# Re-ordering the last embedding and several small sets of products in a two-layer trunk

**Profiler page.** The page is one execution under the profiler, slowest core; times in us unless marked ns, Lnnn a source line. Parts: engine busy times, 40 slices in busy tenths (PEclk is TensorE's granted clock), DMA queues, the critical chain, the costliest instruction groups (busy, mean ns, idle before and its releaser), DMA issues.

```text
span 1611.8 us, 19831 instructions
## 1 busy us (share of the span) xinstructions
PE 1586.8 (98%) x7587; PEld 1308.3 (81%) x7587; DVE 1288.2 (80%) x1522; ACT 1008.9 (63%) x1309; POOL 50.1 (3%) x80
## 2 busy tenths in 40 slices
PE   9999999999999999999899999999999999999996
PEld 8887888888888887887788888888888888888875
DVE  5786888555566776887599999999999999999994
ACT  5655434544455556534587777777777777777774
POOL 3100000100000100000000000000000000000000
PEclk9999999999999999999799999999999999999998
DMA  8444445555555445343699999999999999999980
GB/s 297 147 131 157 149 139 189 183 188 184 198 170 185 147 133 182 131 157 111 231 358 367 368 366 367 368 366 367 370 364 368 364 369 366 361 369 360 367 292 27
DMA packets 292483, 415.48 MB, mean 258 GB/s; under 512 B 15986, under 2 KB 221604, under 8 KB 292388
## 3 DMA queue, kind: packets, MB, share of 16 engines
q1 hardware_dynamic: 289440, 407.69, 75.0%
q0 software_dynamic: 1296, 4.72, 0.7%
q10 hardware_dynamic: 1652, 1.80, 0.3%
HBM read 412.05 MB, written 2.10 MB: 257 GB/s over the span
## 4 chain that ended last, share of the span: by engine, by line
PE 91%; DVE 6%; issue 1%; ACT 1%; POOL 0%; DMA 0%; ACTq 0%; POOLq 0%; DVEq 0%
PE ps L1425 27%; PE ps L1427 27%; PE ps L1426 27%; DVE wlo L892 3%; PE ps L1647 2%; PE ps L1851 1%; PE ps L1520 1%; PE ps L1482 1%; PE ps L1530 1%; DVE alo L892 1%; ACT whi L542 1%; DVE arena L1159 0%; PE ps L1625 0%; DVE arena L1154 0%; PE ps L1834 0%
## 5 line engine op out<-in xcount | busy, mean ns | idle before, releaser
L892 DVE TENSOR_TENSOR wlo<-arena,whi 128x1024 fp32r<-128x1024 f32 x774 | 911.4, 1220 | 134.5 <-ACT whi L542 121.0
L542 ACT ACTIVATE whi<-arena 128x1024 fp32r<-128x1024 f32 x774 | 773.8, 1052 | 155.6 <-PE ps L1427 147.1
L1425 PE MATMUL ps<-whi,ahi 128*128 128x512 f32 (+1 forms) x2040 | 814.1, 399 | 0.2
L1427 PE MATMUL ps<-wlo,ahi 128*128 128x512 f32 (+1 forms) x2040 | 796.5, 390 | 0.0
L1426 PE MATMUL ps<-whi,alo 128*128 128x512 f32 (+1 forms) x2040 | 794.9, 390 | 0.0
L1427 PEld LDWEIGHTS ps<-wlo,ahi 128*128 128x128 f32 x2040 | 383.3, 188 | 81.5
L1425 PEld LDWEIGHTS ps<-whi,ahi 128*128 128x128 f32 x2040 | 383.7, 188 | 79.0 <-issue 5.0
L1426 PEld LDWEIGHTS ps<-whi,alo 128*128 128x128 f32 x2040 | 384.3, 188 | 74.3 <-issue 0.5
L892 DVE TENSOR_TENSOR alo<-ps,ahi 128x256 fp32r<-128x256 f32 (+3 forms) x144 | 79.1, 557 | 41.5 <-ACT ahi L542 40.2
L672 ACT ACTIVATE ahi<-ps 128x256 fp32r<-128x256 f32 x88 | 33.8, 384 | 84.9 <-PE ps L1851 84.9
L542 ACT ACTIVATE ahi<-ps 128x512 fp32r<-128x512 f32 (+3 forms) x64 | 39.4, 623 | 73.2 <-PE ps L1745 28.9
(11 more groups left out here) (215 smaller groups left out, 797.9 us busy)
## 6 DMA issues: line engine op xcount, KB each, us to landing
arena<-in_moe_wg SPq DMA_DIRECT2D x176, 512.0 KB, 7.1
arena<-in_moe_wu SPq DMA_DIRECT2D x176, 512.0 KB, 8.9
arena<-in_moe_wd SPq DMA_DIRECT2D x176, 512.0 KB, 8.4
arena<-in_w_in SPq DMA_DIRECT2D x112, 512.0 KB, 4.5
arena<-in_w_branch SPq DMA_DIRECT2D x24, 512.0 KB, 4.3
arena<-in_dense_wg SPq DMA_DIRECT2D x22, 512.0 KB, 4.0
arena<-in_dense_wu SPq DMA_DIRECT2D x22, 512.0 KB, 5.0
arena<-in_dense_wd SPq DMA_DIRECT2D x22, 512.0 KB, 4.1
```

Source lines behind the costliest of these rows:

```text
L542: return nc.scalar.activation(dst, src, ACT.Copy)
L892: return V.tensor_tensor(dst, src, hi.bitcast(f32), ALU.subtract)
L1425: TE.matmul(o, ahi[:, sa], whi[:, sw], start=start, stop=False)
L1427: return TE.matmul(o, ahi[:, sa], wlo[:, sw], start=False, stop=stop)
```

**Starting point.**

- time, median of 3 runs: 1614.55 us (1613.32 to 1615.06)
- the profiled execution, its own time: 1613.53 us
- its span in the trace: 1611.8 us
- busy share of the span: TensorE 98%, VectorE 80%, ScalarE 63%, GpSimd 3%
- L1425, L1426, L1427 on the chain that ended last: 27% each
- first weight product starts: 11.40 us
- granted TensorE clock, mean of the span: 0.991

**Reference program.**

```python
for i in range(DEPTH):                      # two layers, 256 tokens, 1024 channels
    z = rmsnorm(h, norm_mix[i]) @ w_in[i]   # split among three mixers and the gates
    a, b, c = hgrn2(...), sparse_attention(...), stick_breaking(...)
    h = h + merge(gates, a, b, c) @ w_out[i]
    v = rmsnorm(h, norm_ffn[i])
    h = h + (swiglu(v) if i == 0 else moe_swiglu(v))       # top 2 of 8 experts
    ple_g = sigmoid(rmsnorm(h, norm_ple[i]) @ ple_gate[i])
    h = h + ple_g * (p[i] @ ple_proj[i])                   # the embedding
return rmsnorm(h, norm_final)
```

**Patch.**

- Last embedding: both halves of the projection come ahead of turning h; the gate's second half is formed for tile 0 through both of its granules and then for tile 1; the final norm, its scaling and the stores go tile by tile, and tile 1's scaling is shared by ScalarE and VectorE. The factor sqrt(1024) moves from the norm into the product with the gain row.
- Opening: x is loaded in two halves of channels around the first granule; only the first half is turned ahead of the first products, the second after granule 0; the gains are turned in two sets; the filler transposes (`keep_busy`) ahead of the first product go from 24 to 8.
- Router: 14 filler transposes after the router's products and 10 after the positions.
- HGRN2 levels: only the columns that the level keeps are multiplied (64 for 128) and copied.
- Heads: even and odd heads (rows 0 to 63 and 64 to 127 of the array) alternate, where before all even heads came first; the stick-breaking outputs are grouped by pairs.

```diff
-            for t in range(NT):
-                sp.dma_start(h[:, t * D:(t + 1) * D], x[0, t * P:(t + 1) * P, :]).then_inc(x_landed, 16)
             for n in range(M0):
+                if n < 2:
+                    for t in range(NT):
+                        o = t * D + 512 * n
+                        sp.dma_start(h[:, o:o + 512], x[0, t * P:(t + 1) * P, 512 * n:512 * n + 512]).then_inc(x_half[n], 16)
...
+                before_last = 2 * 3 * DEPTH
+                for t in range(NT):
+                    pool.wait_ge(squares, before_last + t + 1)
+                    link(pool.tensor_scalar(ss[:, t:t + 1], last_ss[:, t:t + 1], 1.0, D * EPS, ALU.mult, ALU.add))
+                for t in range(NT):
+                    pool.wait_ge(squares, before_last + NT + t + 1)
+                    link(pool.tensor_tensor(ss[:, t:t + 1], ss[:, t:t + 1], last_ss[:, 2 + t:3 + t], ALU.add))
+                    pool.tensor_tensor(rstd(3 * DEPTH, t), ss[:, t:t + 1], neg_half[:, 0:1], ALU.pow).then_inc(rstd_ready, 1)
...
                     for half in range(2):
-                        if half == 1:
-                            gate_of(layer, 1)
                         for t in range(NT):
+                            if half == 1:
+                                act.wait_ge(*((gate_tile0, 1) if t == 0 else (gemm_done, first + 5)))
+                                nc.scalar.activation(wk(T + 1024 + t * 512, 512), bank(GATE[1] + t), ACT.Sigmoid,
+                                                     scale=rstd(3 * layer + 2, t)).then_inc(ple_gate_ready, 1)
                             act.wait_ge(h_last, 2 * half + t + 1)
                             nc.scalar.activation(squares_out[:, (2 * half + t) * 512:(2 * half + t + 1) * 512],
                                                  h[:, t * D + half * 512:t * D + half * 512 + 512], ACT.Square,
                                                  accum_out=last_ss[:, 2 * half + t:2 * half + t + 1]).then_inc(squares, 1)
-            act.wait_ge(rstd_ready, 3 * DEPTH + 1)
+            act.wait_ge(rstd_ready, 3 * DEPTH + 2)
             act.wait_ge(u_ready, 4)
-            nc.scalar.activation(u_nat(1), u_nat(1), ACT.Copy, scale=rstd(3 * DEPTH, 1)).then_inc(out_scaled[1], 1)
...
-                    acc = wk(HACC, 1024).rearrange("p (a t) -> p a t", t=P)
-                    V.copy_predicated(acc, masks[:, level * P:(level + 1) * P].unsqueeze(1).broadcast_to([P, 8, P]),
-                                      bank(4 if level % 2 == 0 else 6, 1024).rearrange("p (a t) -> p a t", t=P))\
-                        .then_inc(dve_step, 1)
+                    keep = masks[:, level * P:(level + 1) * P]
+                    if level == 0:
+                        V.copy_predicated(wk(HACC, 1024).rearrange("p (a t) -> p a t", t=P),
+                                          keep.unsqueeze(1).broadcast_to([P, 8, P]),
+                                          bank(4, 1024).rearrange("p (a t) -> p a t", t=P)).then_inc(dve_step, 1)
+                    else:
+                        m = 1 << (level - 1)
+                        b = 64 // m
+                        acc = wk(HACC, 1024).rearrange("p (a b two m) -> p a b two m", a=8, two=2, m=m)[:, :, :, 1, :]
+                        V.copy_predicated(acc, blocks(keep, m)[:, :, 1, :].unsqueeze(1).broadcast_to([P, 8, b, m]),
+                                          bank(4 if level % 2 == 0 else 6).rearrange("p (a b m) -> p a b m", a=8, m=m))\
+                            .then_inc(dve_step, 1)
...
+                    dve.wait_ge(gain_row_landed, 32)
                     for half in range(2):
                         for t in range(NT):
                             gated(half, t).then_inc(h_last, 1)
-                        dve.wait_ge(gain_row_landed, 32)
-                        dve.wait_ge(h_last, 2 * half + 2)
-                        for t in range(NT):
+                            dve.wait_ge(h_last, 2 * half + t + 1)
                             o = slice(half * 512, half * 512 + 512)
-                            V.tensor_tensor(u_nat(t)[:, o], h[:, t * D + half * 512:t * D + half * 512 + 512], gain_row[:, o],
-                                            ALU.mult).then_inc(u_ready, 1)
+                            V.scalar_tensor_tensor(out=u_nat(t)[:, o], in0=h[:, t * D + half * 512:t * D + half * 512 + 512],
+                                                   scalar=float(D ** 0.5), in1=gain_row[:, o], op0=ALU.mult, op1=ALU.mult)\
+                                .then_inc(u_ready, 1)
                     dve.wait_ge(u_ready, 4)
             dve.wait_ge(rstd_ready, 3 * DEPTH + 1)
             V.tensor_scalar(u_nat(0), u_nat(0), rstd(3 * DEPTH, 0), None, ALU.mult).then_inc(out_scaled[0], 1)
+            dve.wait_ge(rstd_ready, 3 * DEPTH + 2)
+            V.tensor_scalar(u_nat(1)[:, 0:512], u_nat(1)[:, 0:512], rstd(3 * DEPTH, 1), None, ALU.mult).then_inc(out_scaled[1], 1)
...
-                for k, i in sorted((head_place(i, len(heads)), i) for i in heads):
+                placed = [(head_place(i, len(heads)), i) for i in heads]
+                for k, i in sorted(placed) if one_bank else placed:
...
-                    for n in range(SB_H):
-                        o = bank(4, SEQ, (n // 2) * SEQ)[head_rows(n)]
-                        v = [zs(3, t)[:, n * DH:(n + 1) * DH] for t in range(NT)]
-                        TE.matmul(o[:, 0:P], v[0], wk(K1 + head_place(n, 8) * P, P), start=True, stop=True)
-                        at1 = (QT if n < 4 else KT) + head_place(n, 4) * SEQ
-                        TE.matmul(o[:, P:SEQ], v[0], wk(at1, P), start=True, stop=False)
-                        last = TE.matmul(o[:, P:SEQ], v[1], wk(at1 + P, P), start=False, stop=True)
+                    for pair in range(SB_H // 2):
+                        two = []
+                        for n in (2 * pair, 2 * pair + 1):
+                            at1 = (QT if n < 4 else KT) + head_place(n, 4) * SEQ
+                            two.append((bank(4, SEQ, pair * SEQ)[head_rows(n)],
+                                        [zs(3, t)[:, n * DH:(n + 1) * DH] for t in range(NT)],
+                                        wk(K1 + head_place(n, 8) * P, P), at1))
+                        for o, v, w0, at1 in two:
+                            TE.matmul(o[:, 0:P], v[0], w0, start=True, stop=True)
+                        for o, v, w0, at1 in two:
+                            TE.matmul(o[:, P:SEQ], v[0], wk(at1, P), start=True, stop=False)
+                        for o, v, w0, at1 in two:
+                            last = TE.matmul(o[:, P:SEQ], v[1], wk(at1 + P, P), start=False, stop=True)
...
+                    m = 1 << level
                     for k in range(8):
                         xs = wk(HX[level % 2] + k * P, P)
-                        last = TE.matmul(bank(6 if level % 2 == 0 else 4, P, k * P), xs, xs, start=True, stop=True)
+                        last = TE.matmul(bank(6 if level % 2 == 0 else 4, 64, k * 64).rearrange("p (b m) -> p b m", m=m), xs,
+                                         blocks(xs, m)[:, :, 1, :], start=True, stop=True)
...
             keep_busy(16)
-            pe.wait_ge(gains_landed, 64)
             rows = 6 * KC + DEPTH
-            TE.transpose(bank(4, rows), gain_rows[0:rows, :], ident[0:rows, 0:rows]).then_inc(gains_turned, 1)
-            pe.wait_ge(x_landed, 32)
-            for half in range(2):
-                transpose_h("mix", half)
-            keep_busy(24)
+            pe.wait_ge(first_gain, 16)
+            TE.transpose(bank(4, 2 * KC), gain_rows[0:2 * KC, :], ident[0:2 * KC, 0:2 * KC]).then_inc(gains_turned, 1)
+            pe.wait_ge(x_half[0], 32)
+            transpose_h("mix", 0)
+            keep_busy(8)
+            pe.wait_ge(gains_landed, 48)
+            pe.wait_ge(gains_ready, 1)
+            TE.transpose(bank(4, rows, 64), gain_rows[0:rows, :], ident[0:rows, 0:rows]).then_inc(gains_turned, 1)
...
+                        if g == 0:
+                            if layer == 0:
+                                pe.wait_ge(x_half[1], 32)
+                            else:
+                                pe.wait_ge(h_half, h_ready(0, "ple", 1))
                             transpose_h("mix", 1)
...
                     router_products(range(6, 8)).then_inc(router_done, 1)
+                    keep_busy(14, 0)
                     pe.wait_ge(sel_ready, 1)
                     s0, s1 = wk(SEL, NE), wk(SEL + 16, NE)
                     TE.matmul(bank(1, NE, 0), later[:, :], s0, start=True, stop=True)
@@ -1793,6 +1836,7 @@
                     TE.matmul(bank(1, NE, 8), later[:, :], s1, start=False, stop=True).then_inc(pos_done, 1)
                     TE.matmul(bank(4, NE), ones[:, :], s0, start=True, stop=False)
                     TE.matmul(bank(4, NE), ones[:, :], s1, start=False, stop=True).then_inc(total_done, 1)
+                    keep_busy(10, 0)
...
+                def second_proj():
```

(67 more changed lines are left out.)

**Effect.** Faster: a run takes 0.55% less time than it did.

The changed kernel takes 1604.22 us (median of 4 runs, 1604.15 to 1610.52); the kernel before took 1614.8 us beside it. The medians differ by 10.6 us. The ratio, which takes in all runs, is 0.9945 with a 95% interval of 0.9932 to 0.9958, that is 8.9 us less (6.8 to 11.0). Three of the four runs lie within 0.1 us of each other at 1604.2 us with a mean granted clock of 0.996. The profiled execution is the remaining one, 1610.52 us at 0.991, so its trace (span 1608.8 us) shows less of the gain than the median; what it misses shows in the first and third experiment.

A forecast was written before the change was run, and what follows sets the result against it. TensorE was taken to bound the kernel where the change acts, the experts' stretch running at the weight transfers' rate. Terms -2.1 - 0.4 + 0.5 - 1.2 - 2 - 0.3 = -5.5 us gave 1609.0 us, likely 1604 to 1614.

The forecast's parts named there:

- The end: Behind the last gate product: only the second tile's work remains, its store issued at about 1605.7, 2.1 us less.
- The embedding: Last embedding: projecting the second half ahead fills the 1.89 us wait for h but uncovers its split; 0.4 us less.
- The router: Router: 24 filler transposes at half clock overfill waits of 2.12 and 1.41 us, up to 2 us more; booked +0.5 us.
- That exception: Router: fillers bring the clock back before the gathering products, which would give back 3 us.
- the reason given: Router: the clock is at 0.50 in 780 to 785 us and fell at about 776.8, ahead of the new filler.
- The HGRN products: HGRN levels: columns halve, but 8-column products take 115 ns against 121 for 128-column ones; about 1.2 us less at most.
- The heads: Head products, 20.5 us: alternating row halves could overlap them; booked 2 us of a possible 9.
- The opening: Opening: products start about a microsecond sooner, but eight turnings of h move into the busy stretch; 0.3 us less.
- The way to slower that was named: Opening and router: thinner filler lets the clock fall to 0.5 for some 12 us, router filler overruns; about 1618 us.

The follow-up runs named there:

- the first and third experiment: First: changed kernel without its 24 filler transposes in the router, 1608.86 us; third: changed kernel with the opening of the kernel before, 1603.42 us.
- The small sets: Kernel before with only heads alternating, stick-breaking outputs by pairs and half the columns in the HGRN levels: 1612.33 us, ratio 0.9982.

**Why the prediction held in sum, and which of its terms did not.**

Measured were 1604.22 us, 0.9945 of before (0.9932 to 0.9958). The time was forecast as 1609.0 us within 1604 to 1614: the direction was right and the time lies 0.2 us inside the lower edge. That it lies inside at all is in part luck: the changed kernel has two times some 6.3 us apart, 1604.2 us with an early return of the clock (three runs of four) and 1610.5 us without, and the forecast had booked the second case.

**Main cause.** The gain has no single source. The two largest are the new last embedding with the end, and an early return of the clock in the router. The embedding and the end, put alone into the kernel before, give 0.9972 (4.5 us). The fillers, taken out of the changed kernel, raise its median from 1604.22 to 1608.86 us (4.6 us; by the ratios 3.4); added alone to the kernel before they give 0.9989 (1.8 us, an interval that includes zero), as only half of those runs have the early return. The small sets alone give 0.9982 (2.9 us), the opening alone 1.0004. Together -4.5 - 2.9 - 1.8 + 0.6 = -8.6 us, and the whole change measures -8.9 us by its ratio. Each of these has an interval of 1.5 to 2.3 us either way, so the close agreement is in part luck, and a joint effect of two or three us would not show.

**The end: mechanism right, size too small.** The forecast was 2.1 us from the earlier issue of the second store. That issue came where it was put, at about 1605.7 instead of 1607.84 us. What the term left out is that only one store remains behind it. Before, both were issued within 0.84 us and moved back to back, and from the second issue to the end of the span it took 4.0 us; now the first tile's store leaves ahead and it takes 3.1 us. The stretch behind the last product fell from 11.3 to 8.3 us, 3.1 for 2.1.

**The embedding: right against one trace, too small against three.** Expected were 0.4 us, since projecting ahead fills a wait but uncovers the splitting of h. Against the trace of the kernel before, that is what came: the wait of 1.89 us is gone, a new one of 1.36 us for the split stands behind the turning, and 0.5 us remain. What the term left out is the clock. In three later traces that kept the old order, it fell to half for 3.4 us behind that wait, and the stretch from the first combining product to the last gate product took 34.8 us instead of 33.2. With the new order it took 32.7 us in all four traces, with no fall. So the new order gave 0.5 or 2.1 us, and with the 3.1 us of the end 3.6 to 5.2 us; the runs with this part alone gave 4.5 us (2.6 to 6.3). How often the old order has the fall in runs without a trace isn't known.

**The router: this is the step that failed.** Booked were +0.5 us: the fillers were to overfill TensorE's waits by up to 2 us, with 3 us given back only if they brought the clock back before the products that gather the experts' tokens. That exception is what happened in most runs of the change. With the fillers taken out of the changed kernel, all five runs took 1608.3 to 1610.0 us at a mean clock of 0.991 to 0.993; with them three of four took 1604.2 us at 0.996. In the one trace of an early return (the changed kernel with the old opening) half clock lasted 6.8 us, where it lasted 20.5 us in the traces of the kernel before and of the changed kernel, and from the router's first product to the first expert's product it took 16.0 us, against 20.5 us in the changed kernel's own trace. The size, too, was short: the gathering products are not all that ran slowly. In the changed kernel's own trace the expert's first products ran at half clock for another 4.0 us, one in 0.43 us instead of 0.23, which is some 1.9 us more by estimate. With the 4.5 us ahead of them that makes 6.4, against 6.3 us between the two times of the changed kernel. And the reason given, that the clock falls ahead of the fillers, does not always hold. It fell 2.3 us ahead of them in the changed kernel's own trace, without an early return; in the trace of the early return they began 0.7 us before it fell. So these fillers did not keep the clock up, but the time until it returned was shorter. Added alone to the kernel before, they split ten runs into five near 1610.2 and five near 1616.7 us, so the term is a draw of two values, not one. What decides in a single run wasn't tried.

**The HGRN products: right in direction, an upper bound used as the term.** It was said that 8-column products take 115 ns per instruction and so halving 128 columns can't save much, at most 1.2 us. By those figures the bound is 1.4 us (27.2 less 224 times 0.115), and a bound is no forecast. It saved 0.7 us (26.5 for 27.2).

**The heads: right, with a size that was picked.** 2 us were booked of a possible 9, with no working for either, and 2.2 us came (18.3 for 20.5), so the closeness is luck. The pairs of the stick-breaking outputs add about 0.26 us in the first layer (3.04 to 2.78 us from their first product to the next weight product). The Trainium skill's page "TensorEngine Tiling (Array Packing)" says under "Key Properties" that different tiles of the array can load weights and multiply in parallel. The 128-column heads agree, 2.58 to 2.03 us for 24 instructions; the 256-column ones show no gain, 1.14 us for 8 before and after.

**The opening: wrong, without weight.** Forecast were -0.3 us, since the first products were to start about a microsecond sooner; alone it measures 1.0004 (0.9994 to 1.0014). Against the trace of the kernel before the first product did not come sooner, 11.62 for 11.40 us: it waited for the first weight granule, which landed at about 9.1 us and was split until 11.5. Against three other traces of the old opening, where it came at 13.2 to 13.8 us, it did. There the 16 turnings of h took 3.67 us instead of 1.97. The way to slower that was named, half clock behind the thinner filler, did occur, for 3.4 us in two traces and 6.8 us in a third, and not for 12. The Trainium skill's page "TensorE: Matmul & The Clock Gate" (Part 1) calls the number of slow products at a start run-variable for one and the same kernel. The traces agree in so far as the old opening, the same in five kernels, ran its turnings of h at 123 ns each in two traces and at 229 ns in three.

**What to carry to other kernels.**

In a tail of dependent steps, split the work so that one tile's whole tail, its store included, runs under the other tile's products; count the transfers left behind the last issue as well as the issue. Where a stretch of light TensorE work lets the clock fall, fillers in it can pay even when they don't prevent the fall, as the clock may return sooner; but time such a change over many runs and read the mean granted clock of each, since a median over two groups describes neither. That mean also counts the time behind the last product, where TensorE has no work left. A profile is one execution: before the traces of two kernels are subtracted, hold each one's time and clock against those of the timed runs, and look at the same stretch in the traces of other kernels that share it.

**What the runs showed of the hardware that was not expected.**

- One program takes two times some 6.3 us apart, with nothing else changed: 1604.2 and 1610.5 us for the changed kernel. The mean granted clock tells them apart, 0.996 and 0.991.
- The half clock lasted 20.5 us in the router of five traced executions, 17.1 us in two and 6.8 us in one. The five traces without fillers there have 17.1 or 20.5 us; the three with them have 20.5 twice and 6.8 once.
- A wait of 1.89 us ahead of 16 turnings was followed by 3.4 us of half clock in three traces and by none in a fourth. With that wait filled, and 1.36 us of waiting behind the turnings instead, none of four traces has a fall there.
- The column of the granted clock does not show every slow stretch: in the opening 16 turnings of h took 1.97 us in two traces and 3.67 us in three, and it reads 1.00 in all five.
